# Prompt attention: values as the standing operand, turned probabilities moving, and the row's sum divided out while turning

## The chip, the core and the metric

The kernel runs on one core of one Trainium2 chip. The metric is the device time of one execution in microseconds, smaller is better; it is stated as the median of several runs of the same kernel. The engines named below are TensorE (PE in the profile; its weight loads have a row of their own, PEld), VectorE (DVE), ScalarE (ACT), GpSimd (POOL) and SyncE (SP, which issues DMAs). TensorE's clock has two levels, 1.2 and 2.4 GHz; the profile gives the clock that was granted as a share of the upper one, so 0.50 and 1.00.

## The reference, cut to what matters

One step of a one-layer hybrid decoder: attention heads and HGRN2 heads in parallel, then an expert layer. The change is in the attention over the prompt (1024 tokens, 8 heads of 64). Every query reads the keys of three dilated windows, and the three parts are mixed by their softmax denominators:

```python
ATT_BRANCHES = ((128, 1), (512, 4), (2048, 16))
def combine_branches(parts):
    m = jnp.stack([p_[0] for p_ in parts])
    l = jnp.stack([p_[1] for p_ in parts])
    acc = jnp.stack([p_[2] for p_ in parts])
    w = jnp.exp(m - jnp.max(m, axis=0, keepdims=True))
    den = jnp.sum(w * l, axis=0)
    num = jnp.sum(w[..., None] * acc, axis=0)
    return num / den[..., None]

def attention_prompt(q, k, v):
    parts = [dilated_branch_prompt(q, k, v, d, w // d) for (w, d) in ATT_BRANCHES]
    out = combine_branches(parts).astype(q.dtype)
    ...
```

That equals one softmax over all earlier keys in which a key that lies in c of the three windows counts c times. The kernel computes it so: it adds log(c), or -1e30 where c is 0, to the scores.

## The kernel before, in words

The program goes through its stages one after the other: `project_in`, `attend_prompt`, `attend_sample`, `hgrn`, `project_out`, `expert_inputs`, `expert_outputs`. All data here is float32. Only `attend_prompt` (L404 to L606) is changed; a barrier of all engines stands before and after it.

The queries and keys lie with features on the partitions, two heads (64 features each) to 128 partitions; the values lie with tokens on the partitions. Work is cut into blocks. A block is one tile of 128 queries of one head against all keys up to it, so tile i (0 to 7) has i+1 key tiles. A turn of the loop (`turns`, two of them, L468, L533, L572) handles two pairs of heads: 32 blocks, n = 0 to 31, with the tile `n // 2 % 8` and the head of the pair `n % 2`. Each tile width thus comes 8 times in the stage, and the stage has 64 blocks with 288 key tiles.

For a block, in this order:

- TensorE, `scores` (L481): queries standing (64 rows of the array), keys moving, up to 512 at a time, into one of two double PSUM banks.
- VectorE, `add_bias` (L542, L546): adds the bias, writes the sums to SBUF (`probs`), takes the row's maximum (the instruction has a second record, the read of its accumulator), and negates it.
- ScalarE, `exps` (L576): the exponential in place, and the row's sum (`total`).
- TensorE, `turn` (L493): each 128x128 piece of `probs` is transposed into PSUM, in groups of four pieces.
- ScalarE, `copy_pieces` (L587): copies a group to SBUF (`turned`).
- TensorE, `values` (L505): per key tile, the turned piece standing, 64 columns of the values moving, summed in PSUM with queries on the partitions; the two heads of a pair lie side by side.

And once for two blocks (one tile, both heads): VectorE, `scale_out` (L553, L555) divides by the row sums; TensorE, `turn_out` (L514) transposes the result so that features lie on the partitions; ScalarE, `copy_out` (L594) stores it.

The order on each engine is the program's. TensorE is one block ahead with the scores: `scores(n + 1)`, `turn(n)`, `values(n - 1)`, and after every second block `turn_out`. VectorE goes `add_bias(n)`, and at every second block `scale_out` of an earlier tile. ScalarE goes `exps(n)`, `copy_pieces(n - 1)`, and at every second block `copy_out`. The loop over `turns` is a loop of the machine (`Fori`), with waits for counts held in registers; the `settled` increments keep such waits apart.

Of the kernel before, what the change touches and what calls it, by code (L numbers as in the profile page):

```python
# [9 lines left out]
ALU = mybir.AluOpType  # L10
# [3 lines left out]
P = 128  # L14
# [5 lines left out]
T = SEQ + NS  # L20
# [3 lines left out]
H, DH = 8, 64  # L24
# [17 lines left out]
XT0 = 0  # L42
F0 = XT0 + DC * T
V0 = F0 + 5 * 4 * T
# [359 lines left out]
def attend_prompt(nc, x, m, kv_out, windows_shifted):  # L404


    psum, at, arena = m["psum"], m["at"], m["arena"]
    with ExitStack() as c:
        sem = lambda n: nc.alloc_semaphore(name=n)
        word = W0  # L410
        bias = at(word, SEQ); word += SEQ
        probs = at(word, 2, SEQ); word += 2 * SEQ
        turned = at(word, 2, SEQ); word += 2 * SEQ
        pair_q = at(word, 2, SEQ); word += 2 * SEQ
        pair_k = at(word, 2, SEQ); word += 2 * SEQ
        out_tok = at(word, 2, P); word += 2 * P
# [14 lines left out]
        out_scaled = sem("out_scaled")  # L431
        out_turned = sem("out_turned")
        out_copied = sem("out_copied")
        settled = {e: sem(f"settled_{e}") for e in ("pe", "act", "dve")}
# [30 lines left out]

        @block.tensor
        def _(pe):
            with pe.Fori(0, H // 2 // PAIRS) as turns:  # L468
                def scores(n):
                    pair, half, i = n // (2 * TT), n % 2, tile[n]  # L470
                    r = slice(64 * half, 64 * half + 64)
                    if n % (2 * TT) == 0:
                        pe.wait_ge(pair_staged, turns * (2 * PAIRS) + 2 * pair + 2)
                        pe.sem_inc(settled["pe"], 1)

                    pe.wait_ge(scores_read, turns * BLOCKS + n + 1)
                    pe.sem_inc(settled["pe"], 1)
                    width = (i + 1) * P
                    for s in range(0, width, 512):
                        e = min(width, s + 512)  # L480
                        last = pe.matmul(psum[:, 2 * (n % 2) + s // 512, 0:e - s],  # L481
                                         pair_q[r, pair, i * P:(i + 1) * P], pair_k[r, pair, s:e],
                                         start=True, stop=True)
                    last.then_inc(scores_ready, 1)

                def turn(n):
                    i = tile[n]
                    pe.wait_ge(exp_ready, turns * BLOCKS + n + 1)
                    for b in range(pieces[n]):

                        pe.wait_ge(piece_copied, turns * PIECES + before[n] + b + SPARE - 1)
                        for k in range(4 * b, min(i + 1, 4 * b + 4)):
                            last = pe.transpose(psum[:, 4 + (before[n] + b) % 2, (k % 4) * P:(k % 4 + 1) * P],  # L493
                                                probs[:, n % 2, k * P:(k + 1) * P], m["ident"])
                        last.then_inc(piece_ready, 1)

                def values(n):
                    pair, half, i = n // (2 * TT), n % 2, tile[n]

                    pe.wait_ge(piece_copied, turns * PIECES + before[n + 1] + SPARE)  # L500
                    pe.sem_inc(settled["pe"], 1)
                    pe.wait_ge(out_copied, turns * TILES + n // 2 + 1)
                    pe.sem_inc(settled["pe"], 1)
# [22 lines left out]
                turn_out(TILES - 1)  # L526

        @block.vector
        def _(dve):

            dve.sem_inc(scores_read, 2)
            dve.wait_ge(bias_loaded, 16)
            with dve.Fori(0, H // 2 // PAIRS) as turns:  # L533
                def add_bias(n):
                    width = (tile[n] + 1) * P
                    dve.wait_ge(scores_ready, turns * BLOCKS + n + 1)
                    dve.sem_inc(settled["dve"], 1)

                    dve.wait_ge(piece_copied, turns * PIECES + SPARE + (before[n - 1] if n else -pieces[-1]))
                    dve.sem_inc(settled["dve"], 1)  # L540
                    scores = psum[:, 2 * (n % 2):2 * (n % 2) + 2, :].rearrange("p a b -> p (a b)")
                    dve.tensor_tensor_reduce(probs[:, n % 2, 0:width], scores[:, 0:width],  # L542
                                             bias[:, SEQ - width:SEQ], 1.0, LOWEST, ALU.add, ALU.max,
                                             top[:, n % 2, :]).then_inc(scores_read, 1)
                    dve.drain()
                    dve.tensor_scalar(neg_top[:, n % 2, :], top[:, n % 2, :], -1.0, None,  # L546
                                      ALU.mult).then_inc(max_ready, 1)

                def scale_out(t):

                    dve.wait_ge(values_ready, turns * BLOCKS + 2 * t + 4)
                    dve.sem_inc(settled["dve"], 1)
# [12 lines left out]

        @block.scalar
        def _(act):
# [4 lines left out]
            with act.Fori(0, H // 2 // PAIRS) as turns:  # L572
# [7 lines left out]
                def copy_pieces(n):  # L580
                    width = (tile[n] + 1) * P
                    act.wait_ge(values_ready, turns * BLOCKS + n + 1)
                    act.sem_inc(settled["act"], 1)
                    for b in range(pieces[n]):
                        s, e = 512 * b, min(width, 512 * b + 512)
                        act.wait_ge(piece_ready, turns * PIECES + before[n] + b + 1)
                        act.copy(turned[:, n % 2, s:e],  # L587
                                 psum[:, 4 + (before[n] + b) % 2, 0:e - s]).then_inc(piece_copied, 1)

                def copy_out(t):  # L590
                    pair, i = divmod(t, TT)
                    act.wait_ge(out_turned, turns * TILES + t + 1)
                    act.sem_inc(settled["act"], 1)
# [1583 lines left out]
```

## Time and profile before

| | us |
|---|---|
| median of 3 runs | 3918.21 (3914.49 to 3923.96) |
| the profiled execution, whole | 3923.61 |
| its span, first to last instruction | 3921.8 |
| prompt attention in it, from the first transpose to the last copy | 378.7 to 721.6, 342.9 us |
| TensorE busy in that stage | 337.11 |
| VectorE, ScalarE busy in that stage | 72.76, 99.74 |

Outside the span lie 1.8 us. A row with a line number speaks of the source line of the kernel; a matmul's row gives the standing operand as rows * columns and the moving operand as partitions x columns. "Busy" of TensorE counts from the start of one record to a modelled end, and neighbouring matmuls overlap; how far apart the records of a run of equal matmuls start is therefore read from the starts. One matmul of the program can be several records.

### The profile page before, as it was taken

The numbers are of one execution on the slowest core, as the hardware profiler recorded it, in microseconds if no ns is written. First come the engines' busy times: TensorE is split into PE (matmuls) and PEld (weight loads), VectorE is DVE, ScalarE is ACT, GpSimd is POOL, SyncE is SP. The second block draws the span as 40 slices with busy tenths as digits, with TensorE's granted clock in tenths as the row PEclk, the third lists the DMA queues.
The fourth block names the chain that finished last, engine by engine and source line by source line (L and its number), as shares of the span: only waits on it lengthen the run. The fifth ranks groups of instructions, "written<-read, shape, count | busy, mean of one in ns | idle before, by whom it ended". The sixth has DMA issues, their size and how long they took to land. (4 is left out here: it accounts for less than half of the span.)

```text
span 3921.8 us, 54855 instructions
## 1 busy us (share of the span) xinstructions
PE 3540.6 (90%) x20369; PEld 2169.9 (55%) x20369; DVE 2538.1 (65%) x5057; ACT 1322.1 (34%) x2597; POOL 955.0 (24%) x1082
## 2 busy tenths in 40 slices
PE   7998999879799989889898887979599999999998
PEld 4666767418544655555455454545355555555554
DVE  4221222214422339999797887979688888888887
ACT  2000222214111002347556474747222222222222
POOL 0000000000000000357667684958311111111110
PEclk9998555785599999999898998989899999999998
DMA  3222900444031235575776858586988888888884
GB/s 151 85 86 104 329 3 0 190 180 139 25 145 35 91 107 186 205 218 204 257 236 222 277 192 265 197 258 212 375 320 293 294 293 294 293 294 293 293 294 171
DMA packets 272958, 794.71 MB, mean 203 GB/s; under 512 B 34609, under 2 KB 142257, under 8 KB 232785
## 3 DMA queue, kind: packets, MB, share of 16 engines
q1 hardware_dynamic: 235856, 523.16, 39.0%
q0 software_dynamic: 36864, 268.45, 19.5%
q8 instruction: 141, 2.31, 0.2%
q14 instruction: 97, 0.79, 0.1%
HBM read 660.86 MB, written 197.66 MB: 219 GB/s over the span
## 5 line engine op out<-in xcount | busy, mean ns | idle before, releaser
L1598 PE MATMUL psum<-arena 128*128 128x400 f16 x6144 | 1114.9, 341 | 40.1 <-DVE arena L1646 40.1
L1947 PE MATMUL psum<-arena 128*128 128x400 f16 x6144 | 1049.3, 332 | 26.7 <-DVE arena L1982 26.7
L1598 PEld LDWEIGHTS psum<-arena 128*128 128x128 f16 x6144 | 605.0, 100 | 477.1 <-DVE arena L1646 44.3
L1947 PEld LDWEIGHTS psum<-arena 128*128 128x128 f16 x6144 | 596.4, 97 | 479.5 <-DVE arena L1982 27.1
L1570 POOL TENSOR_SCALAR arena<-arena 128x128 f16<-128x128 f16 x800 | 632.1, 804 | 157.8 <-PE psum L1625 131.3
L112 POOL DMA_INDIRECT arena<-in_experts,arena x256 | 303.0, 1183 | 1287.7 <-DVE arena L145 1184.6
L145 DVE SCALAR_TENSOR_TENSOR arena<-arena 128x1024 f32<-128x1024 f32 x256 | 332.4, 1298 | 26.7 <-issue 17.3
L131 ACT ACTIVATE arena<-arena 128x1 f32<-128x1 f32 x256 | 51.3, 200 | 869.8 <-DVE arena L124 869.4
L1989 DVE TENSOR_TENSOR arena<-arena,psum 128x800 f32<-128x800 f32 x256 | 252.2, 985 | 116.4 <-PE psum L1947 116.4
L124 DVE CUSTOM_DVE_ANT_0 arena<-arena 128x1024 f32<-128x1024 f32 x256 | 312.4, 1222 | 11.8 <-DMA arena<-in_experts,arena 11.6
L1782 DVE TENSOR_SCALAR arena<-arena 128x128 f16<-128x128 f16 x800 | 237.5, 393 | 55.6 <-PE psum L1625 55.6
L1824 ACT ACTIVATE arena<-arena 128x128 f16<-128x128 f16 x800 | 243.7, 387 | 36.8 <-DVE arena L1782 36.4
L1625 PE MATMUL psum<-arena 128*128 128x128 f16 x1600 | 129.7, 227 | 135.1 <-ACT arena L1835 106.7
L319 PE MATMUL psum<-arena 128*128 128x352 f16 x1440 | 219.0, 314 | 24.7 <-DVE arena L361 19.2
L1835 ACT COPY arena<-psum 128x512 f32<-128x512 f32 x200 | 204.7, 1054 | 79.9 <-PE psum L1625 63.8
L1646 DVE SCALAR_TENSOR_TENSOR arena<-arena 128x1024 f16<-128x1024 f32 x128 | 159.5, 1247 | 87.3 <-ACT arena L1816 86.7
L1816 ACT ACTIVATE arena<-arena 128x1024 f16<-128x1024 f32 x128 | 133.7, 1045 | 218.7 <-DMA arena<-in_u_feat 218.4
L1625 PEld LDWEIGHTS psum<-arena 128*128 128x128 f16 x1600 | 110.6, 102 | 171.4 <-issue 116.3
L319 PEld LDWEIGHTS psum<-arena 128*128 128x128 f16 x1440 | 140.2, 98 | 103.6 <-issue 23.8
L542 DVE CUSTOM_DVE_ANT_0 arena<-psum,arena 128x128 f32<-128x128 f32 (+7 forms) x64 | 48.5, 758 | 210.4 <-PE psum L481 195.3
L1275 PE MATMUL psum<-arena 128*128 128x400 f16 x768 | 174.2, 334 | 0.0
L1851 ACT ACTIVATE arena<-psum 128x800 f32<-128x800 f32 x128 | 108.6, 848 | 158.0 <-PE psum L1598 154.0
(233 smaller groups left out, 3824.8 us busy)
## 6 DMA issues: line engine op xcount, KB each, us to landing
arena<-in_u_feat SPq DMA_DIRECT2D x128, 512.0 KB, 5.6
arena<-in_experts SPq DMA_DIRECT2D x128, 512.0 KB, 5.1
scratch_acts<-arena SPq DMA_DIRECT2D x128, 400.0 KB, 3.5
scratch_gates<-arena SPq DMA_DIRECT2D x25, 2048.0 KB, 16.9
arena<-scratch_acts SPq DMA_DIRECT2D x128, 400.0 KB, 5.8
arena<-scratch_gates SPq DMA_DIRECT2D x128, 400.0 KB, 7.2
out_k_win_sample<-in_cache_k SPq DMA_DIRECT2D x32, 1022.0 KB, 29.5
out_v_win_sample<-in_cache_v SPq DMA_DIRECT2D x32, 1022.0 KB, 32.1
```

The costliest lines, as they stand in the source:

```text
L112: pool.indirect_dma_start(out=self.slots[:, k % SLOTS, :], out_offset=None, in_=self.table, in_offset=bass.IndirectOffsetOnAxis(ap=self.in ...
L124: dve.tensor_tensor_reduce(self.slots[:, s, 0:D], self.slots[:, s, 0:D], self.row, 1.0, 0.0, ALU.mult, ALU.add, self.dots[:, s:s + 1]).the ...
L145: dve.scalar_tensor_tensor(out=total, in0=self.slots[:, s, D:2 * D], scalar=self.scaled[:, s:s + 1], in1=total, op0=ALU.mult, op1=ALU.add) ...
L319: last = pe.matmul(psum[:, 3 * j + s, 0:SL], w_parts[:, p, w_part, q, j * P:(j + 1) * P], parts[:, q, x_part, s * SL:(s + 1) * SL], start= ...
L1570: last = pool.tensor_scalar(hots[:, unit["buffer"], i, 0, :], iota, turned[:, 0, token:token + 1], None, ALU.is_equal)
L1598: last = pe.matmul(psum[:, 2 * p + k, 0:SLD], w[:, s, q, :], xs[:, q, k * SLD:(k + 1) * SLD], start=q == 0 and w is u_hi and xs is x_hi, s ...
L1625: last = pe.matmul(psum[:, 6 + g % 2, i * PK:(i + 1) * PK], row[:, 1 + k, :], row[:, 0, :], start=k == 0, stop=k == 1)
L1782: last = dve.tensor_scalar(hots[:, unit["buffer"], i, 1, :], iota, turned[:, 1, token:token + 1], turned[:, 3, token:token + 1], ALU.is_eq ...
L1824: last = act.activation(hots[:, unit["buffer"], i, 2, :], hots[:, unit["buffer"], i, 1, :], ACT.Copy, scale=turned[:, 4, token:token + 1])
L1835: act.copy(gates[:, :, token:token + 4].rearrange("p a t -> p t a"), psum[:, 6 + g % 2, :].rearrange("p (t a) -> p t a", t=4)).then_inc(ga ...
L1947: last = pe.matmul(psum[:, 2 * (n % BANKS) + i, 0:SLD], w[:, s, k, q * P:(q + 1) * P], hs[:, s, k, i * SLD:(i + 1) * SLD], start=k == 0 an ...
L1989: dve.tensor_tensor(y, y, psum[:, b:b + 2, 0:SLD], ALU.add).then_inc(chunk_added, 1)
```

## The change

The source of the loop is now written out: `turns` is a number of the program that builds the kernel, so the registers, their waits and the `settled` increments are gone. The values become the standing operand and the turned probabilities the moving one, so the result comes out with features on the partitions (64 for each head) and `turn_out` is gone. The row's sum is divided out while turning: VectorE multiplies the identity by the reciprocal of the row's sum (`share`), and TensorE turns a piece by a matmul of `probs` (standing) with that diagonal matrix (moving) in place of a transpose. `scale_out` is gone; `share(n - 1)` stands behind `add_bias(n)` on VectorE, and `turn(n)` waits for `share_ready` of its block where it waited for `exp_ready`.

```diff
@@ TensorE @@
-            with pe.Fori(0, H // 2 // PAIRS) as turns:
+            for turns in range(H // 2 // PAIRS):
...
                 def turn(n):
                     i = tile[n]
-                    pe.wait_ge(exp_ready, turns * BLOCKS + n + 1)
+                    pe.wait_ge(share_ready, turns * BLOCKS + n + 1)
                     for b in range(pieces[n]):
 
                         pe.wait_ge(piece_copied, turns * PIECES + before[n] + b + SPARE - 1)
                         for k in range(4 * b, min(i + 1, 4 * b + 4)):
-                            last = pe.transpose(psum[:, 4 + (before[n] + b) % 2, (k % 4) * P:(k % 4 + 1) * P],
-                                                probs[:, n % 2, k * P:(k + 1) * P], m["ident"])
+                            last = pe.matmul(psum[:, 4 + (before[n] + b) % 2, (k % 4) * P:(k % 4 + 1) * P],
+                                             probs[:, n % 2, k * P:(k + 1) * P], shares[:, n % 2, :],
+                                             start=True, stop=True)
                         last.then_inc(piece_ready, 1)
...
                     for k in range(i + 1):
-                        last = pe.matmul(psum[:, 6 + n // 2 % 2, 64 * half:64 * half + 64],
+                        last = pe.matmul(psum[64 * half:64 * half + 64, 6 + n // 2 % 2, 0:P],
+                                         at(V0 + k * 512 + turns * (PAIRS * P) + pair * P + 64 * half, 64),
                                          turned[:, n % 2, k * P:(k + 1) * P],
-                                         arena[:, bass.ds(V0 + k * 512 + turns * (PAIRS * P) + pair * P + 64 * half, 64)],
                                          start=k == 0, stop=k == i)
                     last.then_inc(values_ready, 1)
-
-                def turn_out(t):
-
-                    pe.wait_ge(out_scaled, turns * TILES + t + 1)
-                    pe.transpose(psum[:, 6 + t % 2, P:2 * P], out_tok[:, t % 2, :], m["ident"]).then_inc(out_turned, 1)
...
                     if n >= 1:
                         values(n - 1)
-                    if n >= 3 and n % 2 == 1:
-                        turn_out(n // 2 - 1)
@@ VectorE @@
-                def scale_out(t):
-
-                    dve.wait_ge(values_ready, turns * BLOCKS + 2 * t + 4)
-                    dve.sem_inc(settled["dve"], 1)
-                    dve.reciprocal(inv[:, t % 2, :], total[:, t % 2, :])
+                def share(n):
+
+                    dve.wait_ge(exp_ready, turns * BLOCKS + n + 1)
+                    dve.reciprocal(inv[:, n // 2 % 2, n % 2:n % 2 + 1], total[:, n // 2 % 2, n % 2:n % 2 + 1])
                     dve.drain()
-                    dve.tensor_tensor(out_tok[:, t % 2, :].rearrange("p (h d) -> p h d", h=2),
-                                      psum[:, 6 + t % 2, 0:P].rearrange("p (h d) -> p h d", h=2),
-                                      inv[:, t % 2, :].unsqueeze(2).broadcast_to([P, 2, 64]),
-                                      ALU.mult).then_inc(out_scaled, 1)
+                    dve.tensor_scalar(shares[:, n % 2, :], m["ident"], inv[:, n // 2 % 2, n % 2:n % 2 + 1], None,
+                                      ALU.mult).then_inc(share_ready, 1)
 
                 for n in range(BLOCKS):
                     add_bias(n)
-                    if n >= 3 and n % 2 == 1:
-                        scale_out(n // 2 - 1)
-                scale_out(TILES - 1)
+                    if n >= 1:
+                        share(n - 1)
+                share(BLOCKS - 1)
@@ ScalarE, copy_out @@
-                    act.wait_ge(out_turned, turns * TILES + t + 1)
-                    act.sem_inc(settled["act"], 1)
-                    act.copy(arena[:, bass.ds(XT0 + i * P + pair * T + turns * (PAIRS * T), P)],
-                             psum[:, 6 + t % 2, P:2 * P]).then_inc(out_copied, 1)
+                    act.wait_ge(values_ready, turns * BLOCKS + 2 * t + 4)
+                    act.copy(at(XT0 + i * P + pair * T + turns * (PAIRS * T), P),
+                             psum[:, 6 + t % 2, 0:P]).then_inc(out_copied, 1)
```

What stands on VectorE around the second block of tile 3 (four key tiles). Before (L542 and L546 are `add_bias`, L553 and L555 `scale_out`):

```order
L539 REGISTER_ALU [waits scores_ready]
L542 ISA arena<-psum,arena 128x512 [waits piece_copied]
L542 ISA arena 128x1
L546 TENSOR_SCALAR arena<-arena 128x1
L553 RECIPROCAL arena<-arena 128x2 [waits values_ready]
L555 TENSOR_TENSOR arena<-psum,arena 128x128
```

The division stood here once for two blocks and waited for the values. Now (L525 and L529 are `add_bias` of the block, L535 and L537 `share` of the block before it):

```order
L525 ISA arena<-psum,arena 128x512 [waits piece_copied,scores_ready]
L525 ISA arena 128x1
L529 TENSOR_SCALAR arena<-arena 128x1
L535 RECIPROCAL arena<-arena 128x1 [waits exp_ready]
L537 TENSOR_SCALAR arena<-consts,arena 128x128
L525 ISA arena<-psum,arena 128x640 [waits piece_copied,scores_ready]
```

The division moved to every block, and stands behind the bias work of the next block, which waits for that block's scores.

TensorE before, from the scores of the first block of tile 4 (five key tiles; L481) over a turn (L493), values (L505) to an output turn (L514):

```order
L481 MATMUL psum<-arena 128x512 [waits scores_read]
L481 MATMUL psum<-arena 128x128
L493 MATMUL psum<-consts,arena 128x128 [waits piece_copied,exp_ready]
L493 MATMUL psum<-consts,arena 128x128 x3
L500 REGISTER_ALU
L502 REGISTER_ALU [waits piece_copied]
L505 MATMUL psum<-arena 128x64 [waits out_copied]
L505 MATMUL psum<-arena 128x64 x2
L505 ISA
L505 MATMUL psum<-arena 128x64
L514 MATMUL psum<-consts,arena 128x128 [waits out_scaled]
```

The turn waited there for the exponentials of its block. TensorE now, the same place (L475 scores, L487 turn, L498 values):

```order
L475 MATMUL psum<-arena 128x512 [waits scores_read]
L475 MATMUL psum<-arena 128x128
L487 MATMUL psum<-arena 128x128 [waits piece_copied,share_ready]
L487 MATMUL psum<-arena 128x128 x3
L498 MATMUL psum<-arena 64x128 [waits out_copied,piece_copied]
L498 MATMUL psum<-arena 64x128 x3
```

The scores of the next block still stand ahead of the turn; what the turn waits for is now the share. The output turn is gone, and the values write 64 partitions by 128 columns.

## Rows read from the trace of the kernel before

**Rows 1.** The page, its first line.

```profile
span 3921.8 us, 54855 instructions
```

**Rows 2.** The whole stage: stretch, length, busy of PE, PEld, DVE, ACT, POOL, clock, DMA.

```profile
378.70:721.60 342.90, 337.11 (x1084) 237.62 (x1084) 72.76 (x251) 99.74 (x255) 4.05 (x4) 0.50 0.32 108
```

**Rows 3.** Groups by line in the stage: records, busy, mean ns, idle before.

```profile
L505 PE MATMUL psum<-arena 128*128 x576 | 129.6, 410 | 0.0
...
L493 PE MATMUL psum<-consts,arena 128*128 128x128 f32 x288 | 78.0, 431 | 13.5 <-ACT arena L576 13.5
...
L555 DVE TENSOR_TENSOR arena<-psum,arena 128x128 f32<-128x128 f32 x32 | 9.3, 292 | 2.4
...
L553 DVE RECIPROCAL arena<-arena 128x2 f32<-128x2 f32 x32 | 5.3, 166 | 65.2 <-PE psum L505 65.2
```

**Rows 4.** Waits in the stage: total us, times, longest.

```profile
PE psum L493 <- ACT arena L576: 13.5, 2, 10.1
PEld psum L493 <- ACT arena L576: 6.9, 8, 1.1
```

**Rows 5.** TensorE in order of time, widest tile (8 key tiles): start, length.

```profile
702.79 3.78 PE L481 MATMUL psum<-arena 64*128 64x512 f32 x4
706.50 1.97 PE L493 MATMUL psum<-consts,arena 128*128 128x128 f32 x8
708.26 3.09 PE L505 MATMUL psum<-arena 128*128 x14
...
712.85 3.51 PE L505 MATMUL psum<-arena 128*128 x16
716.16 0.42 PE L514 MATMUL psum<-consts,arena 128*128 128x128 f32 x1
716.37 3.51 PE L505 MATMUL psum<-arena 128*128 x16
```

**Rows 6.** All engines around the bias work of the widest tile, in order of time.

```profile
532.93 1.97 PE L493 MATMUL psum<-consts,arena 128*128 128x128 f32 x8
...
533.37 1.23 DVE L542 CUSTOM_DVE_ANT_0 arena<-psum,arena 128x1024 f32<-128x1024 f32 x1 [7.00 <-PE psum L481]
...
534.70 0.15 DVE L546 TENSOR_SCALAR arena<-arena 128x1 f32<-128x1 f32 x1
```

**Rows 7.** The same for a tile of five key tiles.

```profile
485.05 1.11 PE L493 MATMUL psum<-consts,arena 128*128 128x128 f32 x4
...
486.42 0.15 DVE L546 TENSOR_SCALAR arena<-arena 128x1 f32<-128x1 f32 x1
```

**Rows 8.** TensorE in the stage hgrn, in order of time.

```profile
889.74 6.91 PE L700 MATMUL psum<-consts,arena 128*128 128x128 f32 x36 [30.05 <-DVEq L815]
...
916.82 2.08 PE L731 MATMUL psum<-arena 128*128 128x128 f32 x8
918.69 6.87 PE L738 MATMUL psum<-arena 128*128 128x32 f32 x32
925.38 0.99 PE L711 MATMUL psum<-arena 128*128 128x128 f32 x3
```

**Rows 9.** Stretches around changes of the clock; columns as in Rows 2.

```profile
889.70:893.50 3.80, 3.76 (x17) 3.18 (x18) 3.73 (x1) 1.76 (x3) 0.00 (x0) 0.50 0.98 327
893.50:896.70 3.20, 2.86 (x20) 1.86 (x20) 0.83 (x1) 2.74 (x6) 0.00 (x0) 1.00 0.99 327
1075.40:1081.20 5.80, 5.80 (x10) 3.53 (x11) 1.25 (x1) 0.00 (x0) 0.00 (x0) 0.50 0.00 0
1081.20:1085.60 4.40, 4.40 (x15) 2.47 (x13) 2.51 (x2) 0.00 (x0) 0.00 (x0) 1.00 0.00 0
1085.70:1088.00 2.30, 0.00 (x0) 0.00 (x0) 1.22 (x1) 0.00 (x0) 0.00 (x0) 1.00 0.00 0
1088.10:1092.10 4.00, 0.00 (x0) 0.00 (x0) 0.00 (x0) 0.00 (x0) 0.00 (x0) 0.50 0.92 334
912.00:1000.00 88.00, 88.00 (x457) 85.53 (x457) 31.65 (x101) 27.65 (x87) 0.00 (x0) 0.50 0.12 39
```

More of the change, by code:

```diff
@@ L404, in attend_prompt @@
 def attend_prompt(nc, x, m, kv_out, windows_shifted):
-    psum, at, arena = m["psum"], m["at"], m["arena"]
+    psum, at = m["psum"], m["at"]
     with ExitStack() as c:
@@ L415, in attend_prompt @@
         pair_k = at(word, 2, SEQ); word += 2 * SEQ
-        out_tok = at(word, 2, P); word += 2 * P
+        shares = at(word, 2, P); word += 2 * P
         top = at(word, 2, 1); word += 2
@@ L430, in attend_prompt @@
         values_ready = sem("values_ready")
-        out_scaled = sem("out_scaled")
-        out_turned = sem("out_turned")
+        share_ready = sem("share_ready")
         out_copied = sem("out_copied")
-        settled = {e: sem(f"settled_{e}") for e in ("pe", "act", "dve")}
         block = c.enter_context(nc.Block())
@@ L473, in scores @@
                         pe.wait_ge(pair_staged, turns * (2 * PAIRS) + 2 * pair + 2)
-                        pe.sem_inc(settled["pe"], 1)
                     pe.wait_ge(scores_read, turns * BLOCKS + n + 1)
-                    pe.sem_inc(settled["pe"], 1)
                     width = (i + 1) * P
@@ L500, in values @@
                     pe.wait_ge(piece_copied, turns * PIECES + before[n + 1] + SPARE)
-                    pe.sem_inc(settled["pe"], 1)
                     pe.wait_ge(out_copied, turns * TILES + n // 2 + 1)
-                    pe.sem_inc(settled["pe"], 1)
                     for k in range(i + 1):
-                        last = pe.matmul(psum[:, 6 + n // 2 % 2, 64 * half:64 * half + 64],
+                        last = pe.matmul(psum[64 * half:64 * half + 64, 6 + n // 2 % 2, 0:P],
+                                         at(V0 + k * 512 + turns * (PAIRS * P) + pair * P + 64 * half, 64),
                                          turned[:, n % 2, k * P:(k + 1) * P],
-                                         arena[:, bass.ds(V0 + k * 512 + turns * (PAIRS * P) + pair * P + 64 * half, 64)],
                                          start=k == 0, stop=k == i)
                     last.then_inc(values_ready, 1)
-                def turn_out(t):
-                    pe.wait_ge(out_scaled, turns * TILES + t + 1)
-                    pe.transpose(psum[:, 6 + t % 2, P:2 * P], out_tok[:, t % 2, :], m["ident"]).then_inc(out_turned, 1)
                 scores(0)
@@ L522, in _ @@
                         values(n - 1)
-                    if n >= 3 and n % 2 == 1:
-                        turn_out(n // 2 - 1)
                 values(BLOCKS - 1)
-                turn_out(TILES - 1)
         @block.vector
@@ L532, in _ @@
             dve.wait_ge(bias_loaded, 16)
-            with dve.Fori(0, H // 2 // PAIRS) as turns:
+            for turns in range(H // 2 // PAIRS):
                 def add_bias(n):
@@ L536, in add_bias @@
                     dve.wait_ge(scores_ready, turns * BLOCKS + n + 1)
-                    dve.sem_inc(settled["dve"], 1)
                     dve.wait_ge(piece_copied, turns * PIECES + SPARE + (before[n - 1] if n else -pieces[-1]))
-                    dve.sem_inc(settled["dve"], 1)
                     scores = psum[:, 2 * (n % 2):2 * (n % 2) + 2, :].rearrange("p a b -> p (a b)")
@@ L547, in add_bias @@
                                       ALU.mult).then_inc(max_ready, 1)
-                def scale_out(t):
-                    dve.wait_ge(values_ready, turns * BLOCKS + 2 * t + 4)
-                    dve.sem_inc(settled["dve"], 1)
-                    dve.reciprocal(inv[:, t % 2, :], total[:, t % 2, :])
+                def share(n):
+                    dve.wait_ge(exp_ready, turns * BLOCKS + n + 1)
+                    dve.reciprocal(inv[:, n // 2 % 2, n % 2:n % 2 + 1], total[:, n // 2 % 2, n % 2:n % 2 + 1])
                     dve.drain()
-                    dve.tensor_tensor(out_tok[:, t % 2, :].rearrange("p (h d) -> p h d", h=2),
-                                      psum[:, 6 + t % 2, 0:P].rearrange("p (h d) -> p h d", h=2),
-                                      inv[:, t % 2, :].unsqueeze(2).broadcast_to([P, 2, 64]),
-                                      ALU.mult).then_inc(out_scaled, 1)
+                    dve.tensor_scalar(shares[:, n % 2, :], m["ident"], inv[:, n // 2 % 2, n % 2:n % 2 + 1], None,
+                                      ALU.mult).then_inc(share_ready, 1)
                 for n in range(BLOCKS):
                     add_bias(n)
-                    if n >= 3 and n % 2 == 1:
-                        scale_out(n // 2 - 1)
-                scale_out(TILES - 1)
+                    if n >= 1:
+                        share(n - 1)
+                share(BLOCKS - 1)
         @block.scalar
@@ L571, in _ @@
             act.sem_inc(values_ready, 2)
-            with act.Fori(0, H // 2 // PAIRS) as turns:
+            for turns in range(H // 2 // PAIRS):
                 def exps(n):
@@ L591, in copy_out @@
                     pair, i = divmod(t, TT)
-                    act.wait_ge(out_turned, turns * TILES + t + 1)
-                    act.sem_inc(settled["act"], 1)
-                    act.copy(arena[:, bass.ds(XT0 + i * P + pair * T + turns * (PAIRS * T), P)],
-                             psum[:, 6 + t % 2, P:2 * P]).then_inc(out_copied, 1)
+                    act.wait_ge(values_ready, turns * BLOCKS + 2 * t + 4)
+                    act.copy(at(XT0 + i * P + pair * T + turns * (PAIRS * T), P),
+                             psum[:, 6 + t % 2, 0:P]).then_inc(out_copied, 1)
                 for n in range(BLOCKS):
```

## The prediction, made before the changed kernel had run

> **What bounds the kernel now.** I read the page first. It gives the span that the sum is made against [rows 1]. The chain on the page ends in the last stage and says nothing of this one, but a barrier closes each stage, so what prompt attention takes longer or shorter shows in full at the end. The next view was the busy time of the stage as one stretch: TensorE is busy 337.11 of 342.90 us, VectorE 72.76 and ScalarE 99.74, and TensorE's clock is 0.50, 1.2 GHz, from end to end [rows 2]. So TensorE's own work sets this stage. The waits agree: a turn waited for exponentials for 13.5 and 6.9 us, and 10.1 of it is the start of the stage [rows 4]. The order of TensorE in time then shows the price of each kind of work [rows 5]. A group of 8 transposes starts at 706.50 and its successor at 708.26, 0.220 us each. The 16 records of the values from 712.85 to 716.16 take 0.207 each. The scores of the widest tile take 3.71 (702.79 to 706.50).
>
> How many records a matmul has is in the groups by line: 288 key tiles give 288 records where they are transposed, but 576 where they are multiplied [rows 3]. A float32 matmul is two records, a transpose is one.
>
> **The change part by part, at 1.2 GHz.**
>
> Turning. 288 transposes of one record become 288 matmuls of two. Both move 128 float32 columns of 128 rows. I take 0.220 for the second record as for the first: 288 x 0.220 = +63.4 us. The bound from above is the group of eight matmul records of L731, 916.82 to 918.69, 0.234 each with the start of the group in it [rows 8]: 288 x (0.468 - 0.220) = +71.4. From below 0, were a turn by a matmul as cheap as a transpose, which the two records rule out for this dtype; I keep 50 as the lower end, for records closer together than any of these.
>
> Values. 576 records stay 576. Now they move 64 columns and cost 0.207, and L738, which moves only 32, costs 0.209 (918.69 to 925.38, 32 records) [rows 8]: the standing operand of 128 columns sets both. After the change 64 columns stand and 128 move. That is a transpose's movement, 0.220: 576 x 0.013 = +7.5. Bounds: 0, and +15.6 with 0.234.
>
> Output turn. 32 of L514 go, 716.16 to 716.37 [rows 5]: 32 x 0.21 = -6.7. VectorE's two instructions and ScalarE's wait for it go too; those engines have cover, and I count nothing.
>
> The new wait. This is the term that decides. The turn of block n now needs its share. VectorE makes that behind the bias work of block n+1, and the bias work of n+1 needs the scores of n+1, which TensorE issues just ahead of the turn of n. Nothing stands between them on TensorE: the values of n-1 are queued behind the waiting turn. So TensorE is idle from the end of the scores until VectorE has added the bias, found the maximum, negated it and made the share. Before, the turn needed exponentials made a whole block earlier, and this VectorE time lay under transposes and values; that was the cover. Its length by rows: for eight key tiles the scores give way to the next work at 532.93 and the negated maximum is ready at 534.85, 1.92 us [rows 6]; for five, 485.05 to 486.57, 1.52 us [rows 7]. That is 0.133 for each key tile, so 1.45 at the mean of 4.5 tiles. The share adds a reciprocal, 0.166, and one multiplication of 128x128. The latter lies between the small scalar multiplication, 0.15 [rows 6], and the 128x128 division, 0.292 [rows 3]; I take 0.22. Three handoffs cost 0.10 to 0.04 each (the accumulator's read and the negation lie 0.10 apart, as 1.23 + 0.15 of the 1.48 us from 533.37 to 534.85 are work) [rows 6], together 0.24. Sum 1.45 + 0.166 + 0.22 + 0.24 = 2.08 us. It comes at 62 of the 64 blocks; the last block of each half has no scores ahead. 62 x 2.08 = +129. Of today's waits 6.9 are inside it [rows 4], so +122. A restarted TensorE pays the start of a group again, 1.87 - 8 x 0.22 = 0.11 us: 62 x 0.11 = +7. With 0.15 or 0.292 for the multiplication the term moves by -4 or +5. An end from below is near 0, if VectorE could make the share first; its order excludes that. ScalarE is no limit: its copies of a block come after the exponentials of the next, which start when the negated maximum is ready, and the first group of four turned pieces takes 8 x 0.22 = 1.8 us.
>
> The loop written out. Registers, their waits and the increments go. TensorE is idle only 5.8 us of the stage as the rows give it [rows 2], the start of the second half in it, so between -3 and 0; a longer program has to be fetched, which the first half does today without a stall that I can see. I take 0. GpSimd's copies and the DMA queues keep their order.
>
> Sum at 1.2 GHz: 63.4 + 7.5 - 6.7 + 122 + 7 = +193 us.
>
> **The clock.** It was at the lower level here with TensorE 98% busy, and in hgrn for 88 us with TensorE 100% busy [rows 9]. Being busy doesn't raise it alone. The stretches that were followed by 2.4 GHz were dense float32 records through all 128 rows: 3.8 us of transposes of L700 [rows 8, 9], and 5.8 us from 1075.4 to 1081.2 [rows 9]. The stretches that were not mix in scores through 64 rows [rows 5] or records that a weight load holds, as the values here and L738. After the change turn and values are one dense stretch of 4 records per key tile, each through 128 rows and 128 columns: 0.88 us per tile, 7.0 us for eight tiles, 6.2 for seven, 5.3 for six, 4.4 for five. In the rows such work had gone on for 3.8 and 5.8 us when the clock rose; I take their mean, 4.8. So in the wide tiles the clock rises. Whether it holds is open: it was lost after 2.3 us of idle (1085.7 to 1088.0) [rows 9], and the new wait has 1.6 to 2.5. If it is lost at every wait, a block wins half of what is left of its stretch and half of the next scores (3.71, and some 0.43 less for each tile fewer): 1.1 + 1.85, 0.7 + 1.65, 0.25 + 1.4, and nothing at five tiles, 7.0 us for the three widths, 8 blocks of each, -56. If it holds from five tiles on, all of that work halves: (7.0 + 3.7)/2 = 5.4, 4.75, 4.1, 3.4, together 17.6, times 8, -141. I take the middle, -100.
>
> So the stage loses 193 - 100 = 93 us: 3923.6 + 93 = 4016.6 for the profiled execution. That one lies 5.4 above the median of the runs, so 4011 there, and I say 4010.
>
> **The rivals.**
>
> The clock holds. Once up it survives the waits, and narrow tiles run at 2.4 GHz too. TensorE's work, 337.1 + 63.4 + 7.5 - 6.7 + 7 = 408, becomes 204; with 129 us of waits and some 6 of starts that is 339, against 342.9: -4, so 3914 and not slower. It decides where 2.1 us of idle leave the clock alone. For it: TensorE's work is denser than before. Against it: the loss after 2.3 us in the rows, and the narrow tiles, whose dense stretches of 0.9 to 3.5 us are shorter than any that was followed by a rise. The Trainium skill ("TensorE: Matmul & The Clock Gate", Part 4: PE-mode transpose) speaks for it: transposes are said not to count as work that raises the clock, so taking 288 of them out of the stage would lift it. By that rule alone the sum would be this rival's -4. The trace disagrees: 3.8 us of transposes alone were followed by 2.4 GHz [rows 8, 9].
>
> The clock never rises. The waits break the work, and the stage stays at 0.50 as it is today. Then nothing comes back: +193, 4111. For it: not one of 64 blocks of today raised it, though wide tiles have transposes and values side by side for more than 5 us. Against it: today's values move half of what they will.
>
> The wait isn't there, because VectorE had the share ready in time. Then +64 at 1.2 GHz, and with longer dense stretches -70 to -140 for the clock: 3840 to 3915. The order of the two instructions on VectorE speaks against it; I give it 2 in 100.
>
> **How the numbers follow.** The forecast has 0.76, the clock that never rises 0.15, the clock that holds 0.07, no wait 0.02. The forecast's own range goes from the clock's two ends and the bounds: 193 - 141 - 17 = +35 to 193 - 56 + 21 = +158, which is 3953 to 4076. To take in part of the case without a rise I go to 4090, and leave out the lowest corner: 3960 to 4090. A difference of less than 0.2% (8 us) can't be told from none here. Slower is the forecast and the clock that never rises, 0.91, and 0.01 of the clock that holds. Of the latter 0.04 is the same and 0.02 faster; with 0.02 for the case without the wait, faster is 0.04.
>
> **What would show it.** In the profile of the changed kernel: TensorE waits some 62 times for the share, 1.6 to 2.5 us each, 120 to 130 us in all; a stage of some 436 us in place of 343; turns with 576 records at about 0.22 (or 0.11) us; values at the same price; a clock of the stage between 0.55 and 0.8, at 1.00 in the second half of wide tiles and at 0.50 in narrow ones. Waits of under 1 us, a clock of 0.50 throughout, or of 1.00 from the first wide tile on, would each make the prediction wrong by the amounts above. All other stages should stay as they are.

## The result, and the profile after

The changed kernel takes 3971.8 us (median of 4 runs, 3965.95 to 3986.5) against 3921.09 for the kernel before in the same comparison: a ratio of 1.0135, 95% interval 1.0102 to 1.0168. It is slower by some 50 us; 89 were forecast, and the time lies in the stated range.

The profiled execution took 3973.62 us. Its stage of prompt attention, from the first turn to the last copy, with the columns of [rows 2]; then a stretch of wide tiles of the third pair of heads, of narrow ones of the fourth, and of wide ones of the fourth:

```profile
378.40:775.90 397.50, 299.00 (x1340) 211.14 (x1340) 82.33 (x320) 105.83 (x256) 4.05 (x4) 0.76 0.29 95
...
640.00:660.00 20.00, 14.24 (x85) 9.98 (x83) 4.96 (x15) 5.92 (x12) 0.00 (x0) 1.00 0.00 1
680.00:700.00 20.00, 14.56 (x43) 7.77 (x41) 4.34 (x21) 4.44 (x14) 0.00 (x0) 0.61 0.00 1
740.00:760.00 20.00, 14.24 (x84) 10.03 (x84) 4.96 (x15) 6.84 (x14) 0.00 (x0) 1.00 0.00 1
```

The stage grew from 342.9 us [rows 2] to 397.5, by 54.6 (93 were forecast); the rest of the program is 5 us shorter, which is within what it varies between the profiles below (3571 to 3590 us). TensorE, busy throughout before, is now idle a quarter of the stage, and in the two stretches of wide tiles its clock is at the upper level in spite of that.

Line groups of the stage (L475 scores, L487 turn, L498 values, L535 reciprocal, L537 share), which answer to [rows 3]:

```profile
L487 PE MATMUL psum<-arena 128*128 128x128 f32 x576 | 108.5, 349 | 107.0 <-DVE arena L537 107.0
L498 PE MATMUL psum<-arena 128*64 128x128 f32 x576 | 101.4, 339 | 0.0
...
L537 DVE TENSOR_SCALAR arena<-consts,arena 128x128 f32<-128x128 f32 x64 | 18.8, 293 | 5.0
...
L535 DVE RECIPROCAL arena<-arena 128x1 f32<-128x1 f32 x64 | 9.8, 153 | 1.6 <-ACT arena L556 1.5
```

The turn has twice its records, and all the idle time of TensorE that has a name stands before it. The waits of the stage, as in [rows 4]:

```profile
PEld psum L487 <- DVE arena L537: 148.9, 62, 10.8
PE psum L487 <- DVE arena L537: 107.0, 62, 10.5
```

One of the 62 is the start of the stage; the other 61 are 96.5 us in the row of the matmuls, 1.58 each. (The row of the weight loads counts from the last load, which ends earlier.) One such wait, all engines in order of time; scores and bias are of a block of seven key tiles, turn and values of blocks of six:

```profile
640.97 1.77 PE L475 MATMUL psum<-arena 64*128 64x512 f32 x4
...
642.77 1.09 DVE L525 CUSTOM_DVE_ANT_0 arena<-psum,arena 128x896 f32<-128x896 f32 x1 [6.19 <-PE psum L475]
643.79 0.08 DVE L525 DVE_READ_ACCUMULATOR2_ANT arena<- 128x1 f32 x1
643.97 0.15 DVE L529 TENSOR_SCALAR arena<-arena 128x1 f32<-128x1 f32 x1
644.04 0.15 DVE L535 RECIPROCAL arena<-arena 128x1 f32<-128x1 f32 x1
...
644.27 0.28 DVE L537 TENSOR_SCALAR arena<-consts,arena 128x128 f32<-128x128 f32 x1
644.61 1.42 PEld L487 LDWEIGHTS psum<-arena 128*128 128x128 f32 x12 [2.49 <-DVE arena L537]
644.61 1.60 PE L487 MATMUL psum<-arena 128*128 128x128 f32 x12 [1.87 <-DVE arena L537]
...
646.14 1.52 PE L498 MATMUL psum<-arena 128*64 128x128 f32 x12
647.60 0.18 PEld L475 LDWEIGHTS psum<-arena 64*128 64x128 f32 x1 [0.17 <-issue]
```

This is the chain of the prediction: scores, bias, maximum, share, turn, one after the other, with TensorE idle for 1.87 us. The prices at 2.4 GHz: 12 records of the turn in 1.53 us, 12 of the values in 1.46.

### The profile page after: what moved, and what is told of

The parts are those of the page before. It is cut to its first block and busy times, and to the rows that moved or that the text cites. A ratio compares the mean times of both kernels' runs of the same rounds, so it can differ in the third digit from the quotient of the medians.

```text
span 3971.7 us, 54609 instructions
## 1 busy us (share of the span) xinstructions
PE 3497.6 (88%) x20625; PEld 2141.5 (54%) x20625; DVE 2548.5 (64%) x5121; ACT 1328.6 (33%) x2596; POOL 953.0 (24%) x1082
## 5 line engine op out<-in xcount | busy, mean ns | idle before, releaser
L525 DVE CUSTOM_DVE_ANT_0 arena<-psum,arena 128x128 f32<-128x128 f32 (+7 forms) x64 | 48.5, 758 | 306.9 <-PE psum L475 292.9
L487 PE MATMUL psum<-arena 128*128 128x128 f32 x576 | 108.5, 349 | 107.0 <-DVE arena L537 107.0
```

## The experiments

Theory A is the prediction's: what costs is the wait of the turn for a share that stands behind the next block's bias work, and what comes back is the clock. The main rival, B: the doubled records of the turn are what costs, and the waits lie where TensorE would be idle anyway. All ratios are to the kernel before in the same comparison.

**The share first (e1).** The order of two calls on VectorE is exchanged, nothing else:

```diff
                 for n in range(BLOCKS):
-                    add_bias(n)
                     if n >= 1:
                         share(n - 1)
+                    add_bias(n)
```

> The changed kernel with one exchange on VectorE: the share of block n-1 is made ahead of the bias work of block n. Theory A (the loss is the wait of the turn for a share that stands behind the next block's bias work): TensorE's waits for the share fall from 149 us to under 20, the stage from 397 us to 240 to 260, since dense work also holds the clock at 1.00 for most of it; the time falls to about 3825. Were the clock to stay at 0.50 without the waits, the stage would be about 400 and the time about 3975. Rival B (the loss is the doubled records of the turn, and the waits lie where TensorE would be idle anyway): less than 20 us come back, 3950 to 3975.

Measured: 3830.45 us, ratio 0.9762 (0.9737 to 0.9786). The stage, and its waits for the share:

```profile
378.40:628.50 250.10, 245.11 (x1340) 173.35 (x1340) 86.73 (x318) 97.89 (x256) 4.04 (x4) 0.89 0.45 152
```
```profile
PEld psum L487 <- DVE arena L537: 23.5, 18, 10.9
```

The same instructions take 250 us in place of 397.5 and beat the kernel before. The waits, by the row of the weight loads, fell from 138.1 (148.9 less the start) to 12.6 us (23.5 less the start; under 20 was expected of the whole). That alone does not make 147: the clock's mean went from 0.76 to 0.89 with them. B falls.

**The loop alone (e2).** The kernel before with the three loops as Python loops, and without the `settled` increments:

```diff
-            with pe.Fori(0, H // 2 // PAIRS) as turns:
+            for turns in range(H // 2 // PAIRS):
```

> The kernel before with only the loop over turns written out (no registers, no settled increments; transposes, values and division as before). Theory A: nothing, 3915 to 3925, the stage 340 to 343 at clock 0.50, since TensorE was idle for only 5.8 us of the stage. Rival C (the longer program costs fetches): 10 us or more slower. Rival D (register waits held TensorE's queue back): 10 us or more faster.

Measured: 3909.3 us, ratio 0.9979 (0.9955 to 1.0003), so no cost of a longer program is seen, and the interval still takes in no change. But its ten runs spread from 3875.01 to 3924.45, and the profiled one is the fastest. The whole stage, and two stretches of it:

```profile
378.40:677.60 299.20, 294.71 (x1083) 207.88 (x1083) 72.37 (x250) 98.28 (x252) 4.05 (x4) 0.58 0.37 124
560.00:620.00 60.00, 60.00 (x186) 40.84 (x184) 13.04 (x38) 16.89 (x39) 0.00 (x0) 0.50 0.00 1
...
630.00:677.00 47.00, 44.66 (x270) 32.09 (x269) 17.70 (x60) 23.15 (x59) 0.00 (x0) 1.00 0.00 1
```

In this execution the clock rose at about 627, where the widest tiles of the third pair of heads give way to the narrow ones of the fourth, and held to the end of the stage, through narrow and wide tiles. The same place of the two pairs before it had passed at 0.50. So 0.50 for the whole stage [rows 2] is what this work mostly gets, not what it must get. None of the expectations had this. One more of the ten executions, 3882.07 us, has a like clock over the whole program (0.906, the profiled one 0.904, the others 0.894 to 0.896). Of 30 executions of the kernel before that ran beside the experiments, 29 have 0.892 to 0.897 and one has 0.900, at 3900.66 us; no profile shows where in it the clock was up.

**The turn by a matmul alone (e3).** The kernel before, with the transposes as matmuls by the identity:

```diff
-                            last = pe.transpose(psum[:, 4 + (before[n] + b) % 2, (k % 4) * P:(k % 4 + 1) * P],
-                                                probs[:, n % 2, k * P:(k + 1) * P], m["ident"])
+                            last = pe.matmul(psum[:, 4 + (before[n] + b) % 2, (k % 4) * P:(k % 4 + 1) * P],
+                                             probs[:, n % 2, k * P:(k + 1) * P], m["ident"],
+                                             start=True, stop=True)
```

> The kernel before with only the 288 transposes turned into matmuls by the identity; the division, the values and the order stay as they were, so there is no wait for a share. Theory A: two records of 0.22 us each where one was, so at 1.2 GHz the stage grows by 63 us to about 403 and the time to 3982; but if denser work through all 128 rows lets the clock rise, the stage falls to between 250 and 350 and the time to 3830 to 3930. The clock of the stage tells the two apart: 0.50 or 0.6 to 0.9. Rival E (a transpose does not count for the clock and a matmul does, as the skill's page has it): the clock is up nearly throughout, the stage under 230.

Measured: 3851.13 us, ratio 0.9829 (0.9805 to 0.9854); the stage:

```profile
378.40:634.50 256.10, 248.06 (x1372) 187.69 (x1372) 73.46 (x256) 99.33 (x257) 4.05 (x4) 0.86 0.45 148
```

288 more records, and the stage is 87 us shorter, because the clock went from 0.50 to 0.86. (The profile is of the fastest of the four executions, 19 us under their median.) So beside today's stage the doubled records, which the prediction put at +63, are no loss where there is no wait. At the upper clock they seem to cost something: e5 below, with half the records in its turns and no share, is 43 us shorter than e1. E's under 230 is missed, but that the clock rises when matmuls take the place of transposes fits E's ground as well as A's.

**The share twice (e4).** In the changed kernel the multiplication by the identity is done twice, with a drain between:

```diff
                     dve.tensor_scalar(shares[:, n % 2, :], m["ident"], inv[:, n // 2 % 2, n % 2:n % 2 + 1], None,
+                                      ALU.mult)
+                    dve.drain()
+                    dve.tensor_scalar(shares[:, n % 2, :], m["ident"], inv[:, n // 2 % 2, n % 2:n % 2 + 1], None,
                                       ALU.mult).then_inc(share_ready, 1)
```

> The changed kernel with the multiplication that makes the share done twice, one after the other, so each of the 62 waits is 0.35 us longer. Theory A: +22 us from the waits (3994) if the clock holds as it does in the changed kernel (0.76 mean in the stage); +45 to +55 us (4020 to 4027) if the longer idle makes the clock fall more often. Rival B (waits are hidden): within 5 us of the changed kernel's 3972.

Measured: 4025.06 us, ratio 1.0262 (1.0234 to 1.029). The stage and its waits:

```profile
378.40:823.90 445.50, 325.14 (x1340) 234.10 (x1340) 99.39 (x376) 104.99 (x252) 4.05 (x4) 0.69 0.25 83
```
```profile
PE psum L487 <- DVE arena L540: 131.2, 62, 11.1
```

61 waits are 120.1 us, 23.6 more than before the edit. The stage is 48 us longer: half of it the waits, half the clock, 0.69 in place of 0.76. That is the second branch of A.

**No share, turns by transposes (e5).** The division is left out of this one; the turns are transposes again and the values stay turned round. Of the edit, the wait:

```diff
-                    pe.wait_ge(share_ready, turns * BLOCKS + n + 1)
+                    pe.wait_ge(exp_ready, turns * BLOCKS + n + 1)
```

> The changed kernel with the share taken out: turns are transposes again and wait only for the exponentials, the values stand and the turned probabilities move, no output turn. The division by the row's sum is left out, so VectorE has only the bias work. Theory A: no wait, one record for a turn; values through 128 columns are dense work of their own, so the clock rises in the wide tiles and holds: stage 195 to 215 us, time 3775 to 3800. Rival F (transposes keep the clock down, only matmul turns lift it): clock 0.50, stage about 335, time about 3910.

Measured: 3789.1 us, ratio 0.9661 (0.9641 to 0.9681), the stage:

```profile
378.40:585.10 206.70, 202.45 (x1051) 129.48 (x1050) 57.93 (x186) 95.75 (x252) 4.06 (x4) 0.91 0.54 180
```

The clock is up here too, with every turn a transpose. F falls. Beside the kernel before, the values are turned round, the output turn and the division are gone and the loop is written out; which of these lifts the clock was not tried one by one. With this order of the tiles it is about the floor for what a cheaper division can reach.

**Work put into the wait (e7).** In the changed kernel, between the scores of n+1 and the turn of n, four matmuls whose result nobody reads (the wait is for the PSUM bank, long free):

```diff
                         scores(n + 1)
+                        pe.wait_ge(scores_read, turns * BLOCKS + n + 3)
+                        for _ in range(4):
+                            pe.matmul(psum[:, 2 * (n % 2), 0:P], m["ident"], m["ident"], start=True, stop=True)
                     turn(n)
```

> The changed kernel with four idle matmuls (identity by identity, 8 records, result unused) put between the scores of block n+1 and the turn of block n, that is into the wait. They add 512 records, some 110 us of work at 1.2 GHz and 55 at 2.4. Theory A (the wait costs twice: as idle time, and as clock lost in it): the clock's mean in the stage goes from 0.76 to over 0.9 and the stage falls from 397 to 335 to 365 us, time 3910 to 3940, though TensorE does more. Rival G (the clock is set by how much of all work is dense, not by the idle between): more than 397 us, time 3972 or more.

Measured: 3907.32 us, ratio 0.9965 (0.9953 to 0.9976), 64 us under the changed kernel. The stage:

```profile
378.40:705.30 326.90, 296.74 (x1836) 222.72 (x1835) 81.66 (x315) 105.20 (x256) 4.05 (x4) 0.98 0.35 116
```

TensorE does some 500 records more, the chain behind the wait is the same, and the stage is 70.6 us shorter; stage and time lie just under A's ranges. G, as it was priced, falls. The clock is 0.98. This parts the two halves of the cost roughly: with the clock up, the waits, filled as they are, leave the stage at 327 us against 250 with the share first. The run takes idle time away and adds dense records at once, so it doesn't tell which of the two holds the clock; e1 takes the idle time away with the same records, and e4 adds idle time with the same records, and in both the clock moves the way A says.

**Better versions (e6, e8, e9).** e6 divides the probabilities themselves on VectorE, ahead of the next bias work, and turns them by a transpose:

```diff
+                    width = (tile[n] + 1) * P
-                    dve.tensor_scalar(shares[:, n % 2, :], m["ident"], inv[:, n // 2 % 2, n % 2:n % 2 + 1], None,
+                    dve.tensor_scalar(probs[:, n % 2, 0:width], probs[:, n % 2, 0:width],
+                                      inv[:, n // 2 % 2, n % 2:n % 2 + 1], None,
```

> The changed kernel with the division done on VectorE on the probabilities themselves (up to 128x1024), ahead of the next block's bias work; the turn is a transpose by the identity. Theory A: TensorE has one record less per key tile than with the share first (250 us), but the chain of bias, exponential and division of a wide tile, 1.5 + 1.35 + 1.5 us, is about as long as TensorE's own work at 2.4 GHz (4.5 us), so waits of some 25 to 40 us come back: stage 210 to 270, time 3785 to 3850. Rival B (records are the cost): at least 40 us faster than with the share first, under 3790.

e8 is e1 with the tiles of each first pair in falling order (`copy_out` follows it):

```diff
-        tile = [n // 2 % TT for n in range(BLOCKS)]
+        tile = [TT - 1 - n // 2 % TT if n < 2 * TT else n // 2 % TT for n in range(BLOCKS)]
```

> The kernel with the share first, and in each first pair of heads the tiles in falling order of width, so the narrow tiles of a half stand together and wide ones follow wide ones over the halves. The sums are the same. Theory A: the clock, which is at 0.50 in the first 25 us of each half with the share first, is up sooner and stays up over the change of halves: stage 220 to 230 in place of 250, time 3800 to 3812. If the narrow tiles lose the clock anyway: within 8 us of 3830.

e9 is both edits together, and e10 is e1 again:

> The division on the probabilities and the tiles wide first, both together: the version that the other runs point to. Theory A: with the division on the probabilities alone the clock's mean in the stage was 0.78 and the stage 244 us; with wide tiles at the start of each half and at its end the clock rose to 0.98 in the other version. Both together: clock over 0.9, stage 205 to 230, time 3785 to 3810, about 15 to 30 us under either alone. If the order of the tiles buys nothing here either (its median was 3826.8 against 3830.5 with the share first): 3815 to 3825.

> The kernel with the share first once more, on the same chip as its rivals for the best version: 3820 to 3840 as before. Its profile tells how much the stage (250.1 us at clock 0.89 in the first profile) varies from one execution to another without a change of the program: if the level of the clock in narrow tiles depends on chance, by up to 20 us.

Measured: e6 3820.95, ratio 0.9745 (0.972 to 0.977); e8 3826.84, 0.9775 (0.9753 to 0.9796); e9 3809.06, 0.9721 (0.9697 to 0.9744); e10 3833.91, 0.9776 (0.975 to 0.9802). The stages, in this order:

```profile
378.40:622.60 244.20, 235.56 (x1052) 146.41 (x1052) 101.35 (x316) 96.31 (x254) 4.05 (x4) 0.78 0.46 152
```
```profile
378.40:608.20 229.80, 221.25 (x1336) 161.84 (x1336) 85.88 (x317) 96.98 (x256) 4.04 (x4) 0.98 0.48 161
```
```profile
378.40:607.90 229.50, 216.32 (x1048) 138.44 (x1048) 101.49 (x320) 96.69 (x256) 4.05 (x4) 0.83 0.49 165
```
```profile
378.40:623.30 244.90, 240.17 (x1340) 169.93 (x1340) 86.69 (x317) 97.54 (x256) 4.05 (x4) 0.91 0.46 155
```

e6's stage and time lie where A said, and B's 3790 is missed. A's ground for it holds only in part: the division of 128x1024 takes 0.75 us and not 1.5, and the waits beside the start are 31.6 us in the row of the weight loads but 7.8 in that of the matmuls. TensorE is idle for under 9 us of the stage; what e6 lacks against e5 is clock, 0.78 in place of 0.91, and why it is lower stays open. e8 is inconclusive: in its profile the stage is 20 us shorter and the clock 0.98, but that profile is of its fastest run (3813.24), and its median is that of e1. e9 lies at the upper edge of what was expected of stage and time, and its clock, 0.83, is under the 0.9; it is 12 us under e6, not 15 to 30. It has the lowest median of all versions with the division, though its interval overlaps that of e6. e10 is e1 within 4 us; its stage differs by 5.2 us from the first profile of the same program, not by 20.

## Why the prediction was right, point by point

**The bound and the new wait: right, the wait too long.** The place, the count and the chain are those of the profile after, and e1 shows that the order on VectorE makes the loss. The wait also grows with the width as forecast, as a rule from 1.07 us behind scores of one key tile to 2.01 behind eight (1.6 to 2.5 were stated). But it is 1.58 us on average where 2.08 was forecast. Two terms were too big. The reciprocal does not wait for the end of the negation (643.97 + 0.15 against a start of 644.04), and from the end of the negation to the turn it is 0.49 us, not 0.63. And I took over the delay from the end of the scores to the bias work, 0.44 from 532.93 to 533.37 [rows 6]. It is 0.10 in the changed kernel. Without a wait behind them the scores of seven key tiles take 1.70 us, as TensorE's order in e1 has it:

```profile
476.07 1.77 PE L475 MATMUL psum<-arena 64*128 64x512 f32 x4
477.77 0.49 PE L487 MATMUL psum<-arena 128*128 128x128 f32 x2
```

So those of the wait above, from 640.97, give way at 642.67, only 0.10 ahead of the bias work. The loop written out took the rest away. In e2, the kernel before without the machine's loop, the bias work of the widest tile starts 0.11 us behind the same point, at the lower clock:

```profile
609.12 1.75 PE L490 MATMUL psum<-consts,arena 128*128 128x128 f32 x7
609.23 1.23 DVE L535 CUSTOM_DVE_ANT_0 arena<-psum,arena 128x1024 f32<-128x1024 f32 x1 [3.18 <-PE psum L478]
```

In e3, which keeps that loop with its registers and `settled` increments on VectorE, it is 0.44 again (470.99 to 471.43), at the upper clock. So some 0.33 us a block, 20 us over 61, left VectorE with the loop. Before the change it lay under TensorE's work and cost nothing; the prediction put it into the new wait, and counted nothing for the loop. The last 0.07 is only where the count begins: the rows take a matmul's idle time from the modelled end of the scores (642.74), a little behind the point where they give way. The waits grew by 96.5 - 3.4 (the one wait of [rows 4] beside the start) = 93 us, not 122.

**Records: the counts right, the starts too cheap.** 576 for the turn, 576 for the values. At 1.2 GHz, 6 records of the turn take 1.57 us and 8 take 2.01, which is 0.22 for each and 0.25 for the start of the group; values, 6 in 1.48 and 8 in 1.90, 0.21 and 0.22. TensorE of the changed kernel in order of time:

```profile
503.50 1.65 PE L487 MATMUL psum<-arena 128*128 128x128 f32 x6 [1.47 <-DVE arena L537]
505.07 1.54 PE L498 MATMUL psum<-arena 128*64 128x128 f32 x6
...
506.55 1.28 PE L475 MATMUL psum<-arena 64*128 64x512 f32 x2
...
515.97 2.08 PE L487 MATMUL psum<-arena 128*128 128x128 f32 x8 [1.61 <-DVE arena L537]
...
517.98 1.97 PE L498 MATMUL psum<-arena 128*64 128x128 f32 x8
...
519.88 1.01 PE L475 MATMUL psum<-arena 64*128 64x512 f32 x1
```

I had 0.11 once a block for the start. With 0.25 + 0.22 it is 0.47 x 64 = 30 us at 1.2 GHz in place of 7. The values, at 0.21 a record, then cost about 2 us more than before and not 7.5. The sum becomes 63 + 2 - 7 + 93 + 30 = 181 against 193; that errors of 29, 6 and 23 us leave only 12 is luck.

**The multiplication of the share** takes 0.29, the upper of the two bounds: an SBUF source made it no cheaper than the division from PSUM.

**The clock: right that it gives back a part, too small, and not where I said.** The mean, 0.76, lies in the stated 0.55 to 0.8. 181 at 1.2 GHz and 54.6 measured leave some 127 us that the clock gave back, nearer the end of my bracket that I called "holds from five tiles on" (141) than its middle (100). But it did neither of the two things of the bracket. From the third pair of heads to the start of the fourth:

```profile
606.40:609.20 2.80, 1.33 (x10) 1.00 (x9) 1.21 (x5) 0.81 (x2) 0.00 (x0) 1.00 0.00 0
610.00:619.20 9.20, 7.59 (x24) 5.24 (x24) 1.34 (x5) 1.67 (x4) 0.00 (x0) 0.50 0.01 2
640.40:667.20 26.80, 19.04 (x112) 13.17 (x111) 6.70 (x20) 8.17 (x17) 0.00 (x0) 1.00 0.00 1
668.00:670.40 2.40, 2.40 (x12) 2.18 (x12) 0.00 (x0) 0.59 (x1) 0.00 (x0) 0.50 0.00 0
671.20:684.00 12.80, 9.25 (x62) 7.18 (x62) 2.72 (x16) 3.63 (x12) 0.00 (x0) 1.00 0.01 1
```

It rose first behind a turn and values of three key tiles, at 606, where I had counted on no rise, and was gone again by 610. Through tiles of five and six it rose and fell three times more, then it held from 640 to past 667, was lost for some 3 us among the blocks of eight, and stayed up from 671 to 684 through the first narrow tiles of the next pair, which I had at 0.50. The second and the fourth pair show the same order, the first all but the rise at 606. The length of one wait doesn't tell which it will be: the clock held over waits of 1.87 and 2.01 us (those ending at 644.61 and 658.44) and was lost within 2 us of the end of one of 1.47 (608.08). So that the time given back came out near the forecast is partly luck. More idle time did cost clock on the whole: in e4 a wait is 0.39 us longer, and the same records keep TensorE busy for 325.14 us in place of 299.00.

**The rivals.** That the clock never rises, and that the wait isn't there, are refuted by the rows above. "The clock holds" was priced at 339 us for the stage; e7 comes near that case, with 327 us and more work, against 343 before. The rule of the Trainium skill that transposes do not count as busy for the clock ("TensorE: Matmul & The Clock Gate", Part 4: PE-mode transpose) is not decided by these runs. The rise in e3, where matmuls took the place of the transposes, would fit it. e5, with a mean of 0.91 and every turn a transpose, shows only that transposes don't keep the clock down beside such values. What speaks against the rule is still the 3.8 us of transposes alone that were followed by 2.4 GHz [rows 8, 9].

**The loop written out:** e2 shows no cost, and a gain on VectorE that the prediction did not see, as above. Two of its ten executions have the higher clock and one of 30 of the kernel before has a little of it; whether the loop makes that rise likelier stays open.

## What to carry to other kernels

When a wait is moved from one producer to another, look at what is queued ahead of the new producer on its engine: here it was work that needed the waiting engine's latest result, and an exchange of two calls was worth 140 us. A delay read from a trace goes into the price of a new wait only if the change leaves its cause in place; here 0.33 us of it left with the loop. Where an engine's clock can change, a price per record at the present level is half an answer: denser work can be faster than less work (e3, e7), and an idle time can be paid a second time, as clock (e4).

## What the runs showed that I had not expected

With the loop written out the old work can run at either level of the clock. In e2 it ran at 0.50 for some 245 us, past the same place of two pairs of heads, and then at 1.00 for the last 47; that execution was 34 us faster than the median of its kernel. And 500 records of useless matmuls in a wait made the stage 70.6 us shorter (e7).
